# Gates joined to the slot transposes, 2 MB expert transfers, logits moved, selection over 16 columns

## The diff under test

The expert weights get a tensor of their own, in which the units of the two experts lie side by side, so that one transfer of 2 MB fills a place of the ring. The one-hot columns and the gates come from one matmul per tile, whose moving operand is the identity beside the high and low parts of the combine weights. The group's choice is made by adding a large negative number to the other groups' logits, and the experts are compared over 16 columns. The first logits of tile 0 and tile 1 are computed at different places of the last unit. In layer 0 ScalarE splits the first half of the first unit ahead of scaling the first tile.

```diff
-            def load_unit(flow, m, row):
-                fetch(ring[m // 2][:, (m % 2) * UCOL:(m % 2 + 1) * UCOL], row + m
-                      ).then_inc(flow.unit_in[m // 2], 16)
...
+            def load_double(flow, j, row):
+                eng.dma_start(ring[j], experts[ds(row + j, 1), :, :].rearrange("o p n -> (o p) n")
+                              ).then_inc(flow.unit_in[j], 16)
...
-                for m in range(AHEAD):
-                    eng.wait_ge(flow.unit_used, before + (m + 1))
-                    load_unit(flow, m, row)
+                for j in range(RING):
+                    eng.wait_ge(flow.unit_used, before + (2 * j + 2))
+                    load_double(flow, j, row)
...
                     if u == 39:
                         eng.wait_ge(qk_done, l * 8 + 8)
-                    if 39 <= u < 42:
-                        load_first(l, [(3, 12, 13)[u - 39]])
+                        load_first(l, 6)
                 eng.wait_ge(pv_done, l * 4 + 4)
-                load_first(l, (14, 15, 5))
-                for u, m in ((W_UNITS - 3, 2), (W_UNITS - 2, 0), (W_UNITS - 1, 1)):
+                load_first(l, 7)
+                for u, j in ((W_UNITS - 3, 1), (W_UNITS - 1, 0)):
                     eng.wait_ge(low_ready, l * W_UNITS + (u + 1 + SLOTS))
-                    load_first(l, [m])
-                for u in range(W_UNITS - SLOTS, W_UNITS):
+                    load_first(l, j)
+                for u, doubles in ((W_UNITS - 2, (4,)), (W_UNITS - 1, (3, 5))):
                     eng.wait_ge(w_used, l * W_UNITS + (u + 1 + SLOTS))
-                    load_first(l, (6 + u % SLOTS, 6 + SLOTS + u % SLOTS))
+                    for j in doubles:
+                        load_first(l, j)
                 eng.wait_ge(h2_low, l * 4 + 4)
-                load_first(l, [4])
+                load_first(l, 2)
...
-                if l == 0:
-                    for t in range(NT):
-                        for half in range(2):
-                            squares(l, half, t)
-                else:
-                    for half in range(2):
-                        for t in range(NT):
-                            squares(l, half, t)
-                    split_first(l, 0)
+                for half, t in [(0, 0), (1, 0), (0, 1), (1, 1)] if l == 0 else [(0, 0), (0, 1), (1, 0), (1, 1)]:
+                    squares(l, half, t)
+                split_first(l, 0)
                 eng.wait_ge(rstd_ready, l * 3 + 1)
                 nc.scalar.activation(xn[:, 0, :], xs[:, 0, :], ACT.Copy, scale=rstd[:, 0:1]
                                      ).then_inc(xn0_ready, 1)
-                if l == 0:
-                    split_first(l, 0)
                 split_first(l, 1)
...
-                        ins = nc.vector.tensor_copy(ws[rows, :], bank[2][rows, S + a:S + a + 1])
+                        parts = bank[2][rows, 0:320].rearrange("p (t n) -> p t n", t=NT)[:, :, P:P + 32].rearrange(
+                            "p t (h e) -> p e t h", h=2)[:, 2 * i + a, :, :]
+                        ins = nc.vector.tensor_reduce(ws[rows, :], parts, AX.XY, ALU.add)
...
-                chain.link(nc.vector.tensor_tensor(goh[:, :, :], four.unsqueeze(1).to_broadcast([P, NT, EG]),
-                                                   gf[:, :, 0:1].to_broadcast([P, NT, EG]), ALU.is_equal))
-                goh4 = goh[:, :, :].unsqueeze(3).to_broadcast([P, NT, EG, EG])
-
-                chain.link(nc.vector.tensor_tensor(
-                    r16[:, :, :].rearrange("p t (g j) -> p t g j", g=EG),
-                    lg[:, :, EG:20].rearrange("p t (g j) -> p t g j", g=EG), goh4, ALU.mult))
-                chain.step(nc.vector.tensor_reduce(
-                    e8[:, :, 0:EG], r16[:, :, :].rearrange("p t (g j) -> p t j g", g=EG), AX.X, ALU.add))
-                top8(e8, em, ei)
+                chain.link(nc.vector.tensor_tensor(other[:, :, :], group_of.unsqueeze(1).to_broadcast([P, NT, NE]),
+                                                   gf[:, :, 0:1].to_broadcast([P, NT, NE]), ALU.not_equal))
+                chain.step(nc.vector.scalar_tensor_tensor(e16[:, :, :], other[:, :, :], NEG, lg[:, :, EG:20],
+                                                          ALU.mult, ALU.add))
+                top8(e16, em, ei)
...
-                chain.link(nc.vector.tensor_tensor(oh_sum[:, :, :], oh[:, 0, :, :], oh[:, 1, :, :], ALU.add))
-                nc.vector.tensor_tensor(sel[:, :, :].rearrange("p t (g j) -> p t g j", g=EG), goh4,
-                                        oh_sum[:, :, :].unsqueeze(2).to_broadcast([P, NT, EG, EG]), ALU.mult
+                nc.vector.tensor_tensor(sel[:, :, :], oh[:, 0, :, :], oh[:, 1, :, :], ALU.add
                                         ).then_inc(sel_ready, 1)
...
-                chain.link(nc.vector.tensor_tensor(oh_sum[:, :, :], oh[:, 0, :, :], oh[:, 1, :, :], ALU.add))
-                nc.vector.tensor_tensor(comb[:, :, :].rearrange("p t (g j) -> p t g j", g=EG), goh4,
-                                        oh_sum[:, :, :].unsqueeze(2).to_broadcast([P, NT, EG, EG]), ALU.mult
+                chain.link(nc.vector.tensor_tensor(comb[:, :, :], oh[:, 0, :, :], oh[:, 1, :, :], ALU.add))
+                chain.link(nc.vector.tensor_copy(with_comb[:, :, P:P + NE], comb[:, :, :]))
+                nc.vector.tensor_copy(with_comb[:, :, 0:P], ident[:, :].unsqueeze(1).to_broadcast([P, NT, P]))
+                nc.vector.tensor_tensor(with_comb[:, :, P + NE:P + 2 * NE], comb[:, :, :],
+                                        with_comb[:, :, P:P + NE].bitcast(f32), ALU.subtract
                                         ).then_inc(comb_ready, 1)
...
                     for t in range(NT):
-                        nc.tensor.transpose(bank[2][:, t * P:(t + 1) * P], pe_01[:, t, base:base + P].bitcast(f32),
-                                            ident[:, :])
-                    for t in range(NT):
-                        ins = mm(bank[2][:, S:S + 2], pe_01[:, t, base:base + P].bitcast(f32),
-                                 comb[:, t, 2 * i:2 * i + 2], start=t == 0, stop=t == NT - 1)
+                        ins = mm(bank[2][:, 160 * t:160 * t + 160], pe_01[:, t, base:base + P], with_comb[:, t, :],
+                                 start=True, stop=True)
...
-                                           {2: lambda: transpose_tile(l, 0), 3: lambda: route_first(l)} if end else {})
+                                           {1: lambda: route_first(l, 0), 2: lambda: transpose_tile(l, 0),
+                                            3: lambda: route_first(l, 1)} if end else {})
```

More of the change, by code:

```diff
@@ L45 @@
 PAIR = 12
-UNIT_IN = 32
+DOUBLES = NE * 3
 M_UNITS = NE * 6
@@ L94, in link, with build @@
         self.join()
-DVE_LINKS = 130
-def build(nc, stream, x, small, blockdiag, norm_rows, tables, masks, out):
+DVE_LINKS = 129
+def build(nc, stream, experts, x, small, blockdiag, norm_rows, tables, masks, out):
     f32, f32r, bf16, i32, u32 = (mybir.dt.float32, mybir.dt.float32r, mybir.dt.bfloat16, mybir.dt.int32,
@@ L138, in build @@
         tri, ones = sb("tri", [P, P], f32r), sb("ones", [P, P], f32r)
-        iota = sb("iota", [P, 2 * CAP + EG])
+        iota = sb("iota", [P, 2 * CAP + 2 * NE])
         cos2, sin2 = sb("cos2", [P, NT, HD]), sb("sin2", [P, NT, HD])
@@ L147, in build @@
         lg = sb("lg", [P, NT, 20])
-        g8, e8 = sb("g8", [P, NT, 8]), sb("e8", [P, NT, 8])
+        g8, e16 = sb("g8", [P, NT, 8]), sb("e16", [P, NT, NE])
         gm, em = sb("gm", [P, NT, 8]), sb("em", [P, NT, 8])
@@ L151, in build @@
         gf, ef = sb("gf", [P, NT, 8]), sb("ef", [P, NT, 8])
-        goh, oh, oh_sum = sb("goh", [P, NT, EG]), sb("oh", [P, 2, NT, EG]), sb("oh_sum", [P, NT, EG])
-        r16 = sb("r16", [P, NT, NE])
+        other, oh = sb("other", [P, NT, NE]), sb("oh", [P, 2, NT, NE])
         rs = sb("rs", [P, 12, NT])
@@ L159, in build @@
         warm = sb("warm", [P, 1])
-        four = iota[:, 2 * CAP:2 * CAP + EG]
+        group_of, index_of = iota[:, 2 * CAP:2 * CAP + NE], iota[:, 2 * CAP + NE:2 * CAP + 2 * NE]
         xn = s0[:, 0:2048].rearrange("p (t d) -> p t d", t=NT)
@@ L190, in build @@
         pe_01 = att_h[:, 512:1024].rearrange("p (t n) -> p t n", t=NT)
+        with_comb = att_h[:, 0:320].rearrange("p (t n) -> p t n", t=NT)
         pt_01 = [att_l[:, 0:256], att_l[:, 256:512]]
@@ L288, in load_tables @@
                 eng.dma_start(s2[:, 0:768], masks).then_inc(table_in, 16)
-                eng.dma_start(iota[:, :], tables[:, 256:388]).then_inc(table_in, 16)
+                eng.dma_start(iota[:, :], tables[:, 256:416]).then_inc(table_in, 16)
                 eng.dma_start(cos2[:, :, :], tables[:, 512:640].rearrange("p (t n) -> p t n", t=NT)
@@ L293, in load_tables, with load_first @@
                               ).then_inc(table_in, 16)
-            def load_first(l, units):
-                for m in units:
-                    load_unit(main, m, l * UNITS + W_UNITS)
```

(72 more changed lines are left out.)

## What the kernel has to compute

```python
h2 = rmsnorm(x, norm2)
g_logits = h2 @ wg + bg                                  # 4 groups
g_prob, g_idx = softmax(g_logits), argmax(g_logits)
e_sel = (h2 @ we + be).reshape(S, 4, 4)[token, g_idx]    # 4 experts of that group
top_v, top_i = top_k(e_sel, 2)
w_top = softmax(top_v) * g_prob[token, g_idx]
combine = one_hot(g_idx * 4 + top_i, 16) * w_top         # summed over the two
for e in range(16):
    act = silu(h2 @ w_gate[e]) * (h2 @ w_up[e])
    out += combine[:, e:e + 1] * (act @ w_down[e])
x = x + out
```

## Where the time went without the edit

| | |
|---|---|
| median of 3 runs | 1075.51 us (1073.75 to 1075.65) |
| the profiled execution | 1075.26 us, span 1073.4 us |
| TensorE matmul busy | 1048.5 us (98%) |
| VectorE, ScalarE busy | 521.6 us, 400.8 us |
| bytes moved | 301.40 MB, mean 281 GB/s |
| share of the chain that ended last | PE 86%, DMA 6%, DVE 3% |
| of it, the expert matmuls (L1254) | 26% |

### Its profile

How to read it: one execution, slowest core, us unless ns; L and a number is a source line. 1 busy time by engine, 2 the same in 40 slices (tenths; PEclk the granted TensorE clock), 3 DMA queues, 4 the chain that set the end, 5 groups by cost and what they waited for, 6 DMA issues and landing times.

```text
span 1073.4 us, 14952 instructions
## 1 busy us (share of the span) xinstructions
PE 1048.5 (98%) x6156; PEld 733.4 (68%) x6156; DVE 521.6 (49%) x736; ACT 400.8 (37%) x532; POOL 8.0 (1%) x24
## 2 busy tenths in 40 slices
PE   8999999999999999999999999999999999999996
PEld 7888889999883434343398888999998634343432
DVE  6859847856741111111187697586566411111112
ACT  6675446555331111111175744465543211111112
POOL 0000000000000000000000000000000000000000
PEclk9999999999989999999999999999999999999999
DMA  9535543435978999999955355433479699999994
GB/s 348 189 128 192 178 173 125 155 126 219 357 274 354 420 422 421 422 420 421 397 197 194 120 197 195 147 115 135 155 292 359 245 422 422 421 421 421 420 422 190
DMA packets 42695, 301.40 MB, mean 281 GB/s; under 512 B 4736, under 2 KB 5376, under 8 KB 6528
## 3 DMA queue, kind: packets, MB, share of 16 engines
q1 hardware_dynamic: 41904, 296.72, 69.7%
q10 hardware_dynamic: 720, 3.67, 0.9%
HBM read 299.33 MB, written 1.05 MB: 280 GB/s over the span
## 4 chain that ended last, share of the span: by engine, by line
PE 86%; DMA 6%; DVE 3%; SPq 3%; issue 1%; ACT 1%; DVEq 0%; ACTq 0%; POOLq 0%; POOL 0%
PE pS L1254 26%; PE pair L1133 8%; PE pair L1135 7%; PE pair L1134 7%; PE pair L1170 7%; PE pair L1171 7%; PE pair L1172 7%; DMA vat<-stream 5%; SPq L280 2%; PE pS L1345 2%; PE pO L1192 2%; PE pS L1358 1%; PE pair L1180 1%; PE pS L1242 1%; PE pO L1431 1%
## 5 line engine op out<-in xcount | busy, mean ns | idle before, releaser
L686 DVE TENSOR_TENSOR low<-raws,high 128x2048 fp32r<-128x2048 f32 x86 | 196.5, 2290 | 109.3 <-ACT high L365 109.2
L365 ACT ACTIVATE high<-raws 128x2048 fp32r<-128x2048 f32 x86 | 164.7, 1917 | 35.5 <-PE pair L1172 15.7
L1133 PE MATMUL pair<-high,act_h 128*128 128x512 f32 x352 | 140.9, 400 | 0.5 <-DVE act_l L968 0.5
L1170 PE MATMUL pair<-act_h,high 128*128 128x256 f32 x480 | 138.2, 288 | 0.1
L1135 PE MATMUL pair<-high,act_l 128*128 128x512 f32 x352 | 137.4, 390 | 0.0
L1134 PE MATMUL pair<-low,act_h 128*128 128x512 f32 x352 | 137.2, 390 | 0.0
L1171 PE MATMUL pair<-act_l,high 128*128 128x256 f32 x480 | 135.7, 283 | 0.0
L1172 PE MATMUL pair<-act_h,low 128*128 128x256 f32 x480 | 135.7, 283 | 0.0
L1254 PE MATMUL pS<-wide,s 128*64 128x512 f32 x576 | 129.0, 596 | 6.4 <-DMA wide<-stream 5.0
L1254 PE MATMUL pS<-raws,s 128*64 128x512 f32 x576 | 128.7, 596 | 0.1
L1254 PEld LDWEIGHTS pS<-wide,s 128*64 128x64 f32 x576 | 39.6, 137 | 83.2 <-issue 70.8
(11 more groups left out here) (227 smaller groups left out, 1444.7 us busy)
## 6 DMA issues: line engine op xcount, KB each, us to landing
raws<-stream SPq DMA_DIRECT2D x160, 1024.0 KB, 6.4
wide<-stream SPq DMA_DIRECT2D x72, 1024.0 KB, 18.5
vat<-stream SPq DMA_DIRECT2D x24, 1024.0 KB, 19.5
s<-stream SPq DMA_DIRECT2D x24, 1024.0 KB, 16.9
vat<-blockdiag ACTq DMA_DIRECT2D x2, 1024.0 KB, 6.8
vat<-norm_rows ACTq DMA_DIRECT2D x3, 512.0 KB, 6.4
xs<-x_in SPq DMA_DIRECT2D x2, 512.0 KB, 4.6
out<-s SPq DMA_DIRECT2D x2, 512.0 KB, 3.0
```

The lines of the kernel that those rows point to most:

```text
L365: nc.scalar.activation(high[:, s, :], raws[:, s, :], ACT.Copy).then_inc(high_ready, 1)
L686: nc.vector.tensor_tensor(low[:, s, :], raws[:, s, :], high[:, s, :].bitcast(f32), ALU.subtract).then_inc(low_ready, 1)
L1133: mm(outs[t], xh(k0 + k, t), high[:, slot, w], start=start and k == 0, stop=False)
L1170: mm(o, high[:, slot, w], xh[:, k, :], start=k == 0, stop=False)
```

## On the chip

Run time stayed within half a per cent, down by 0.43%.

The kernel after takes 1070.35 us (median of 5 runs, 1069.61 to 1071.85), the kernel before 1075.44 us (5 runs, 1073.75 to 1075.65). The ratio is 0.9957, with a 95% interval of 0.9946 to 0.9967: 5.1 us less. The profiled execution of after took 1071.72 us, one of its longer ones, with a span of 1069.9 us. The two traces therefore differ by 3.5 us only.

What follows compares the result with a forecast made beforehand. The prediction took the expert stage to be bound by its loads. From 1075.5 us it added 1.1 (start) and 0.6 (routing) and took off 6.0 (loads), giving 1071.2 us; it predicted 1071.3 us, range 1067.5 to 1077.5 us.

Steps and rivals of the forecast that it cites:

- the loads bound the expert stage: Expert stage: queues move 421 GB/s without a gap; TensorE has less work and waits only 6.4 us in both layers.
- The cheaper slot step: Expert stage: fewer selection matmuls and transposes free some 0.4 us a pair, ending mostly in a longer wait for loads.
- The size of the rate's gain: Expert weight loads: halving transfers, small packets and perhaps pauses saves 1.5% of 199 us, 3.0 us a layer.
- its rival: Expert loads: loss paid per large packet, rate stays 421 GB/s, larger prefetches delay output projection; 1077.5 to 1078.5 us; slower 0.16.
- How much of it reaches the end: Expert stages: the loads' whole gain was counted in the kernel time, 3.0 us a layer, 6.0 us in all.
- The start: Kernel start: ScalarE splits the first half unit before scaling the first tile; TensorE's following work starts about 1.1 us later.
- Routing: Before the expert stages: added gate operations minus shorter selection cost 0.5 us in layer 0 and 0.1 us in layer 1.
- the shorter selection: Routing: selection loses a reduction and an addition, 0.35 us; in layer 0 warm-up matmuls hide it.
- The clock and the logits' place: Logits of the last unit: moving them changes nothing; the sum has no term for the clock.
- the additions: Start and routing: extra work that costs 1.1 us and 0.6 us in the sum.

## Afterwards

### Why the prediction was right about the time

**What made the kernel faster.** The rows of the expert weights grew from 8 KB to 16 KB for each partition. Before with only the 2 MB transfers took 1072.0 us (ratio 0.9968, interval 0.9956 to 0.9981), and after with its transfers cut to 1 MB took 1075.7 us (1.0001, 0.9992 to 1.0010): everything else in the change is worth nothing measurable while the loads run at 421 GB/s. On the faster loads the other parts may be worth up to the 1.7 us between 1072.0 and 1070.4 us, but the intervals of the two ratios overlap, and that stays open.

**That the loads bound the expert stage: right.** TensorE multiplies the last weights within 0.05 us of their landing in every trace. The cheaper slot step did what was forecast and brought nothing where the loads were slow: with the change complete but its transfers cut to 1 MB, TensorE had some 0.35 us less work in each of 16 pairs (forecast: 0.4 us) and waited 6.5 us more for weights.

**The size of the rate's gain: right, its reason: wrong.** The forecast was 1.5% of the load time. A round of eight ring places (16 MB) took 39.75 us before and 39.15 us after, 1.5% less. But the prediction put this on halving the transfers, with their small packets and the pause between two. With 2 MB in one transfer and rows of 8 KB, half the transfers and half the small packets, a round still took 39.75 us. The cost is paid for each large packet. The prediction had a cost for each large packet as its rival, which would have left the rate at 421 GB/s, with the assumption that the large packets stay as they are, when in the same 30 us 1,540 of them had become 783.

In numbers: each of the 16 DMA engines takes 128 packets of 8 KB in a round of 39.75 us, 310.5 ns each, or 64 packets of 16 KB in 39.15 us, 611.7 ns each. If a packet costs a fixed part and a part for its bytes, which two sizes cannot test, 8 KB take 301.2 ns and the fixed part is 9.3 ns. Without it the engines together would move 435 GB/s, an estimate from these two figures. The Trainium skill, "DMA: Bandwidth & Descriptors", section "Where 436 GB/s comes from", states a ceiling of 435.2 GB/s for the sixteen ports through which the DMA engines write into SBUF, and the estimate agrees with it. The Trainium skill, on the same page in the section "Why small descriptors are slow (HBM only)", gives a fixed cost of about 3 cycles a packet, which it counts beside one cycle for every 32 bytes. By that, an estimate, 16 KB instead of 8 KB would save 0.6%, or 1.2 us of the 199 us of loads in a layer; the runs show 1.5%, and the measurement decides.

**How much of it reaches the end: too large.** The sum had 3.0 us a layer. In the traces the expert stage, from its first matmul to the landing of the last weights, is shorter by only 1.0 and 0.9 us. The step that failed is that the whole gain of the rate would reach the end, as if the sixteen engines finished together. A transfer counts when its last share lands. On all engines but the slowest the stage became 2.6 and 2.3 us shorter; the slowest came 1.6 us behind the others in layer 0 of after and 1.4 us in layer 1, and less than 0.1 us behind the next one in before. Where the other 0.4 and 0.7 us of the 3.0 us went is not traced.

In layer 1 this delay began at the front. The change holds back a whole 2 MB of prefetch, where before held back 1 MB, until the normalised tokens are split. It landed at 856.8 us on the slowest engine, after the first refill was issued at 852.4 us, and two of the sixteen engines got to the refill 1.4 us later than the rest. With half of that prefetch early no engine was held up there, and the stage was 204.3 instead of 205.5 us. In layer 0 the 1.6 us arose in the last transfer, and the prefetch does not explain it: the kernel of before with the 2 MB transfers, which holds back as much as after, took 204.0 us there against after's 205.4 us. Packets with the program's own instructions, 16 KB each on one engine, are the likely cause of such delays: in the kernel with half of the prefetch early, one engine of sixteen was 1.3 us behind after the first of them and four after the fourth.

**The start: right in sign, too large.** Splitting the weights before scaling the tile was to cost 1.1 us, with nothing to give it back. The matmuls with `v` of the first two heads began at 176.0 to 176.3 us in three kernels with the old order and at 176.7 us in three with the new one, 0.5 us later on average. Before, TensorE's second unit waited for VectorE's low part anyway, so part of the delay was spare. In before the chain of waits runs through VectorE:

```profile
13.64 3.14 DVE act_l L788 x8
17.21 2.30 DVE low L686
```

and in after it stays on TensorE, which goes to its second unit at 20.09 us, against 19.55 us:

```profile
16.26 1.92 PE pair L1140 x16
18.18 1.92 PE pair L1144 x16
20.09 0.23 PE pair L1158
```

**Routing: wrong in sign.** The forecast was 0.6 us slower. With the clock at its full level, layer 0 took 144.9 us from those matmuls to the first expert matmul in both the old code (the two kernels on before's code, 144.95 and 144.96 us) and the new (144.87 to 144.91 us). Layer 1 took 0.4 us less, 316.65 against 317.05 us. The extra copies for the gates (0.18, 0.29 and 0.18 us) are real. But the shorter selection counts in layer 0 too: it was to be hidden by warm-up matmuls, and with the clock at its full level these end first, so that TensorE waits for the selection in both layers of after (0.7 us each), where the old selection costs 1.0 us in both layers of the kernels on before's code whose routing of layer 0 ran at the full clock. In layer 1 the copies end at 847.37 us, and TensorE is at the last gather until 848.5 us.

**So the sum came out for partly wrong reasons, and in part by luck.** It had -6.0 us for the expert stages, +1.1 us for the start and +0.6 us for routing. The two traces have -1.9 for the expert stages, +0.4 for the start, -0.4 for layer 1's routing and -1.6 for layer 0's, of which nearly all is the lower clock in before. They add up to -3.5 us. That the additions were too dear and the gain of the loads too large cancels in the forecast. The medians differ by 5.1 us; what made the other executions of after 1.4 us or more faster than the profiled one is in no trace. The two delays of a single engine (1.6 and 1.4 us in the profiled one) would be large enough for it, but that is only argued.

**The clock and the logits' place: no difference forecast; open.** The lower clock in layer 0's routing of before is no oddity of its trace. The mean granted clock is on record for every execution: 0.9952 over 22 of before, 0.9950 over 6 of before with only the 2 MB transfers, 0.9964 over 5 of after, 0.9966 over 11 of after with 1 MB transfers. Within the 22 executions of before, 0.001 less clock goes with 0.6 us more time, so the clock may account for some 0.7 of the 5.1 us, an estimate from these figures. Where in the kernel the clock fell is known only for the traced executions. Moving the logits is not shown to be the reason: the kernel of before with 2 MB in rows of 8 KB, with the logits in one place, had 0.9965 over 10. In the traces, two of the three with the logits in one place have the lower level in one routing (6.8 us of it in before, 3.4 us in layer 1 of before with the 2 MB transfers), and none of the three with them spread; but two of those three have it at the start of the kernel. The logits' place wasn't tried by itself.

### What to carry to other kernels

Where loads bound a stage, count the large packets and not only the transfers: rows of 16 KB for each partition moved 1.5% more than rows of 8 KB, and merging two transfers without lengthening the rows moved nothing more. Larger transfers make the prefetch coarser, and what waits longest for its place should be small, or one engine's delay can run into the first refills. Look at all sixteen landings of a transfer and not only at the last: a difference of 1.5 us between two traces can be one engine, and another execution need not show it. Work saved on an engine that waits for the loads comes out as waiting; undo each part alone before it is believed.

### What the runs showed of the hardware

- The queues moved 421 GB/s with packets of 8 KB and 428 GB/s with packets of 16 KB, with no gap in either case. The fixed cost fits 9.3 ns for each packet on its engine. One transfer instead of two, and half the small packets, changed the rate by less than 0.1% (39.75 us a round in both).
- The sixteen landings of one transfer of 2 MB lay up to 4.0 us apart after many rounds (1049.78 to 1053.81 us in before with the 2 MB transfers), and the last one counts.
- Packets of 16 KB with the program's instructions came every 20 to 40 us in the expert stages and took mostly 1.0 to 1.1 us. In the kernel with half of the prefetch early one share of sixteen was 1.3 us behind after the first, and four were 1.1 us or more behind after the fourth.
- TensorE's granted clock fell to 0.50 for 3.4 or 6.8 us once in four of the six traces, besides the last 3 to 6 us of each, and not at the same place: at 309 us in before, at 843 us in before with the 2 MB transfers, at 11.4 us in after and at 11.8 us in after with 1 MB transfers. In before it cost layer 0's routing 1.5 us (146.44 against 144.95 us).
